# Sliding-window attention: softmax's subtraction, sum and normalisation moved to ScalarE, and VectorE's order staggered by one unit

**Trace summary.** One profiled execution on the slowest core, in us unless ns is written; L12 is line 12 of the kernel. 1 busy time (PEld: TensorE's weight loads), 2 busy tenths in 40 slices (PEclk: granted clock), 3 DMA queues, 4 the chain that ended last, 5 costly groups with the idle time before them and its releaser, 6 DMA issues. The chain is left out here.

```text
span 2477.6 us, 25019 instructions
## 1 busy us (share of the span) xinstructions
PE 2103.3 (85%) x9352; PEld 1681.2 (68%) x9352; DVE 1338.8 (54%) x1405; ACT 908.0 (37%) x972; POOL 570.9 (23%) x283
## 2 busy tenths in 40 slices
PE   4985577779999979788998678698789999999992
PEld 3863477668888857565787456387568778877881
DVE  4328544446556425622501441523659899988984
ACT  3112311223322322401310040311368788877872
POOL 3540000030000004242454314055002222212222
PEclk8997788989999979699999899899899999999996
DMA  3220000026555212122232142331349999999993
GB/s 125 94 78 1 9 1 1 34 85 199 185 196 193 85 68 68 58 68 94 85 102 85 50 154 68 138 116 37 111 151 361 367 368 368 374 364 359 365 338 127
DMA packets 167839, 379.78 MB, mean 153 GB/s; under 512 B 14614, under 2 KB 16437, under 8 KB 167631
## 3 DMA queue, kind: packets, MB, share of 16 engines
q1 hardware_dynamic: 153504, 344.35, 39.2%
q10 hardware_dynamic: 8206, 25.28, 2.9%
q0 software_dynamic: 6048, 9.03, 1.0%
HBM read 351.26 MB, written 40.37 MB: 158 GB/s over the span
## 5 line engine op out<-in xcount | busy, mean ns | idle before, releaser
L2387 DVE TENSOR_TENSOR m_lo<-m_raw,m_hi 128x2048 fp32r<-128x2048 f32 x204 | 458.5, 2286 | 9.7 <-ACT m_hi L2327 9.4
L2327 ACT ACTIVATE m_hi<-m_raw 128x2048 fp32r<-128x2048 f32 x204 | 390.0, 1920 | 109.5 <-DMA m_raw<-in_w_exp_gate_dram 67.5
L252 PE MATMUL ps<-xhi,whi 128*128 128x512 f32 x1000 | 396.9, 397 | 35.9 <-DVE xlo L400 12.5
L229 POOL TENSOR_SCALAR whi<-raw 128x2048 fp32r<-128x2048 f32 (+1 forms) x66 | 124.4, 1885 | 1299.8 <-PE ps L254 1286.6
L253 PE MATMUL ps<-xlo,whi 128*128 128x512 f32 x1000 | 393.2, 393 | 0.0
L254 PE MATMUL ps<-xhi,wlo 128*128 128x512 f32 x1000 | 393.2, 393 | 0.0
L231 POOL TENSOR_TENSOR wlo<-raw,whi 128x2048 fp32r<-128x2048 f32 (+1 forms) x66 | 302.0, 4575 | 5.5
L252 PEld LDWEIGHTS ps<-xhi,whi 128*128 128x128 f32 x1000 | 190.4, 190 | 87.3 <-issue 37.1
L252 PE MATMUL ps<-m_hi,xt_hi 128*128 128x512 f32 x544 | 219.0, 403 | 18.1 <-DVE xt_lo L2392 10.1
L254 PEld LDWEIGHTS ps<-xhi,wlo 128*128 128x128 f32 x1000 | 190.2, 190 | 40.3
L253 PEld LDWEIGHTS ps<-xlo,whi 128*128 128x128 f32 x1000 | 190.9, 191 | 38.7 <-issue 0.2
(11 more groups left out here) (434 smaller groups left out, 3265.0 us busy)
## 6 DMA issues: line engine op xcount, KB each, us to landing
m_raw<-in_w_exp_gate_dram SPq DMA_DIRECT2D x68, 1024.0 KB, 6.4
m_raw<-in_w_exp_up_dram SPq DMA_DIRECT2D x68, 1024.0 KB, 7.1
m_raw<-in_w_exp_down_dram SPq DMA_DIRECT2D x68, 1024.0 KB, 6.7
raw<-in_w_in_dram SPq DMA_DIRECT2D x42, 1024.0 KB, 5.2
ada_w<-in_w_ada_dram ACTq DMA_DIRECT2D x48, 512.0 KB, 4.2
y_rows<-hT SPq DMA_DIRECT2D x39, 512.0 KB, 5.2
raw<-in_w_up_dram SPq DMA_DIRECT2D x16, 1024.0 KB, 5.4
raw<-in_w_down_dram SPq DMA_DIRECT2D x16, 1024.0 KB, 5.0
```

The source lines that it names most:

```text
L229: nc.gpsimd.tensor_scalar(whi[:, s, 0:w], raw[:, r, 0:w], 1.0, 1.0, ALU.mult, ALU.mult).then_inc(split_hi, 1)
L252: nc.tensor.matmul(o, lh, rh, start=start, stop=False)
L2327: nc.scalar.activation(m_hi[s][:], m_raw[s][:], ACT.Copy).then_inc(m_split, 1)
L2387: nc.vector.tensor_tensor(m_lo[s][:], m_raw[s][:], m_hi[s][:].bitcast(F32), ALU.subtract).then_inc(m_low, 1)
```

**Old kernel.**

| What | Value |
|---|---|
| Median of 3 runs | 2486.71 us (2480.3 to 2486.87) |
| The profiled execution: its own time, its span | 2479.46 us, 2477.6 us |
| Busy over the span: TensorE, VectorE, ScalarE, GpSimd | 85%, 54%, 37%, 23% |
| Units of the attention: first mask starts, last mask starts | 198.44 us, 255.87 us (8.20 us each) |
| First normalisation ends, last low part ends | 206.4 us, 270.3 us |
| VectorE in 197.8 to 272.5 us | 56.15 us busy |
| ScalarE in the same stretch | 22.75 us busy |
| Mask of a unit (two instructions) | 1.28 us |
| Maximum, subtraction, sum, normalisation (VectorE) | 1.22 us each |
| Small VectorE operations (128x4) | 0.16 to 0.18 us each |
| Exponential of a unit (ScalarE, 128x1024) | 1.06 us |
| Output copy (ScalarE, 128x256) | 0.37 us |
| Transposes of a unit (TensorE) | 1.09 us at full clock, 1.97 us at half |

**Computes.**

```python
s = jnp.einsum('bnqhgd,bnkhd->bnhgqk', qb, kw).astype(jnp.float32) * scale
s = jnp.where(valid[:, None, None, :, :], s, -jnp.inf)
sink = jnp.broadcast_to(
    sinks.astype(jnp.float32).reshape(1, 1, ATTN_KV_HEADS, ATTN_GROUPS, 1, 1),
    s.shape[:-1] + (1,))
probs = jax.nn.softmax(jnp.concatenate([s, sink], axis=-1), axis=-1)[..., :-1]
o = jnp.einsum('bnhgqk,bnkhd->bnqhgd', probs.astype(v.dtype), vw)
```

**Change tried.** ScalarE does four exponentials of 128x256 with the negated maximum as bias and the sum taken by the accumulator, and four scalings with the reciprocal in place of VectorE's normalisation. VectorE's work on a unit is cut into `top` (mask, maximum, sink, negation, gap) and `bottom` (denominator, reciprocal), and `top(i + 1)` stands ahead of `bottom(i)`. On ScalarE `exps(i + 1)` now stands ahead of the copies of unit i, and `norms(i + 1)` behind them. TensorE's order stays.

```diff
@@ -618,8 +618,10 @@
         sink_in, rope_done = early("sink_in"), early("rope_done")
         sinks = place("sinks", o_at + 5440, [P, AH])
         score_pe, turn_pe, value_pe = early("score_pe"), early("turn_pe"), early("value_pe")
-        soft = Steps(early("soft_dve"), "mask", "max", "sink", "shift", "gap", "sum", "den", "inv", "norm")
+        soft_top = Steps(early("soft_top"), "mask", "max", "sink", "neg", "gap")
+        soft = Steps(early("soft_dve"), "den", "inv")
         soft_act = Steps(early("soft_act"), "exp", "sink")
+        soft_norm = early("soft_norm")
         turn_act, att_hi, att_lo = early("turn_act"), early("att_hi"), early("att_lo")
         AU = [(n, g) for n in range(TT) for g in range(AKV)]
         with phase() as block:
@@ -657,7 +659,7 @@
                 def scores(i):
                     n, g = AU[i]
                     if i >= 2:
-                        pe.wait_ge(*soft.at("mask", i - 2))
+                        pe.wait_ge(*soft_top.at("mask", i - 2))
                     for j in range(4):
                         h = 4 * g + j
                         r = slice(AHD * (h % 2), AHD * (h % 2) + AHD)
@@ -670,7 +672,7 @@
                 for i, (n, g) in enumerate(AU):
                     if i + 1 < len(AU):
                         scores(i + 1)
-                    pe.wait_ge(*soft.at("norm", i))
+                    pe.wait_ge(soft_norm, i + 1)
                     if i >= 1:
                         pe.wait_ge(turn_act, 2 * i)
                     for j in range(4):
@@ -709,9 +711,11 @@
                     nc.vector.tensor_tensor(dst, rope_c[:, t % 2, :], rope_s[:, t % 2, :], ALU.add).then_inc(rope_done, 1)
                 dve.wait_ge(rope_done, 7)
                 dve.wait_ge(sink_in, 16)
-                for i, (n, g) in enumerate(AU):
+
+                def top(i):
+                    n, g = AU[i]
                     s, v = att_s[:, i % 2], att_v[:, i % 2]
-                    row_max, gap, esink, total, den, inv = (v[:, 4 * q:4 * q + 4] for q in range(6))
+                    row_max, gap, neg = v[:, 0:4], v[:, 4:8], v[:, 24:28]
                     dve.wait_ge(score_pe, i + 1)
                     if i >= 2:
                         dve.wait_ge(turn_pe, 2 * i - 2)
@@ -722,23 +726,29 @@
                         ins = nc.vector.scalar_tensor_tensor(dst, src, AHD ** -0.5,
                                                              windows[:, min(n, 1)].unsqueeze(1).to_broadcast([P, 2, 2 * P]),
                                                              ALU.mult, ALU.add)
-                    ins.then_inc(soft.sem, 1)
-                    dve.wait_ge(*soft.at("mask", i))
-                    nc.vector.tensor_reduce(row_max, s, AX, ALU.max).then_inc(soft.sem, 1)
-                    dve.wait_ge(*soft.at("max", i))
-                    nc.vector.tensor_tensor(row_max, row_max, sinks[:, 4 * g:4 * g + 4], ALU.max).then_inc(soft.sem, 1)
-                    dve.wait_ge(*soft.at("sink", i))
-                    nc.vector.tensor_tensor(s, s, row_max.unsqueeze(2).to_broadcast([P, 4, 2 * P]), ALU.subtract).then_inc(soft.sem, 1)
-                    nc.vector.tensor_tensor(gap, sinks[:, 4 * g:4 * g + 4], row_max, ALU.subtract).then_inc(soft.sem, 1)
+                    ins.then_inc(soft_top.sem, 1)
+                    dve.wait_ge(*soft_top.at("mask", i))
+                    nc.vector.tensor_reduce(row_max, s, AX, ALU.max).then_inc(soft_top.sem, 1)
+                    dve.wait_ge(*soft_top.at("max", i))
+                    nc.vector.tensor_tensor(row_max, row_max, sinks[:, 4 * g:4 * g + 4], ALU.max).then_inc(soft_top.sem, 1)
+                    dve.wait_ge(*soft_top.at("sink", i))
+                    nc.vector.tensor_scalar(neg, row_max, -1.0, None, ALU.mult).then_inc(soft_top.sem, 1)
+                    nc.vector.tensor_tensor(gap, sinks[:, 4 * g:4 * g + 4], row_max, ALU.subtract).then_inc(soft_top.sem, 1)
+
+                def bottom(i):
+                    v = att_v[:, i % 2]
+                    esink, total, den, inv = (v[:, 4 * q:4 * q + 4] for q in range(2, 6))
                     dve.wait_ge(*soft_act.at("exp", i))
-                    nc.vector.tensor_reduce(total, s, AX, ALU.add).then_inc(soft.sem, 1)
-                    dve.wait_ge(*soft.at("sum", i))
                     dve.wait_ge(*soft_act.at("sink", i))
                     nc.vector.tensor_tensor(den, total, esink, ALU.add).then_inc(soft.sem, 1)
                     dve.wait_ge(*soft.at("den", i))
                     nc.vector.reciprocal(inv, den).then_inc(soft.sem, 1)
-                    dve.wait_ge(*soft.at("inv", i))
-                    nc.vector.tensor_tensor(s, s, inv.unsqueeze(2).to_broadcast([P, 4, 2 * P]), ALU.mult).then_inc(soft.sem, 1)
+
+                top(0)
+                for i in range(len(AU)):
+                    if i + 1 < len(AU):
+                        top(i + 1)
+                    bottom(i)
                     if i >= 1:
                         att_low(dve, i - 1)
                 att_low(dve, len(AU) - 1)
@@ -746,13 +756,25 @@
             @block.scalar
             def _(act):
                 def exps(i):
-                    v = att_v[:, i % 2]
-                    act.wait_ge(*soft.at("shift", i))
-                    nc.scalar.activation(att_s[:, i % 2], att_s[:, i % 2], ACT.Exp).then_inc(soft_act.sem, 1)
-                    act.wait_ge(*soft.at("gap", i))
+                    s, v = att_s[:, i % 2], att_v[:, i % 2]
+                    act.wait_ge(*soft_top.at("neg", i))
+                    for j in range(4):
+                        ins = nc.scalar.activation(s[:, j, :], s[:, j, :], ACT.Exp, bias=v[:, 24 + j:25 + j], accum_out=v[:, 12 + j:13 + j])
+                    ins.then_inc(soft_act.sem, 1)
+                    act.wait_ge(*soft_top.at("gap", i))
                     nc.scalar.activation(v[:, 8:12], v[:, 4:8], ACT.Exp).then_inc(soft_act.sem, 1)
+
+                def norms(i):
+                    s, v = att_s[:, i % 2], att_v[:, i % 2]
+                    act.wait_ge(*soft.at("inv", i))
+                    for j in range(4):
+                        ins = nc.scalar.activation(s[:, j, :], s[:, j, :], ACT.Identity, scale=v[:, 20 + j:21 + j])
+                    ins.then_inc(soft_norm, 1)
                 exps(0)
+                norms(0)
                 for i in range(len(AU)):
+                    if i + 1 < len(AU):
+                        exps(i + 1)
                     for half in range(2):
                         act.wait_ge(turn_pe, 2 * i + half + 1)
                         if i >= 2:
@@ -760,7 +782,7 @@
                         nc.scalar.activation(att_t[:, i % 2, 4 * half:4 * half + 4, :],
                                              ps[:, 4 + half, :].rearrange("p (a n) -> p a n", n=P), ACT.Copy).then_inc(turn_act, 1)
                     if i + 1 < len(AU):
-                        exps(i + 1)
+                        norms(i + 1)
                     act.wait_ge(value_pe, i + 1)
                     nc.scalar.activation(att_slot(xhi, i), att_out(i), ACT.Copy).then_inc(att_hi, 1)
 
```

**Effect.** The kernel now needs 0.96% more time.

The changed kernel took 2510.05 us, the median of 4 runs (2501.76 to 2513.95), against 2486.79 us before: 1.0096 times as long, with a 95% interval of 1.0063 to 1.0128, or 23 us slower. The profiled execution took 2501.76 us, its span is 2499.9 us, 22.3 us longer than the span before.

The account below looks back on a forecast made before the run. A loop through three engines' queues was to bound the attention stage: 206.8 us, plus 80 for six turns, plus 13, ending near 300 instead of 270.3. So 2486.7 grows by 29 to 2515 us, range 2504 to 2525.

Parts of the forecast that it names:

- ring through three queues: In the attention stage, TensorE, VectorE and ScalarE queue orders close a loop per unit: 11.8 us full clock, 14.1 half, 13.3 expected.
- busy sums: Engine work per attention unit: VectorE drops to some 4 us, ScalarE about 5.8 us; by these alone the change wins.
- Output copy and exponentials: ScalarE, after one unit's normalisation: copying its output and doing the next unit's four exponentials, 2.8 us.
- Copies of the transposes: ScalarE, behind the next unit's exponentials: two copies that the values matmuls need, 1.1 us.
- Values: TensorE's values matmuls of a unit, behind ScalarE's copies: 1.6 us at full clock or 2.9 at half.
- Scores: TensorE's scores matmuls for unit i+2, issued behind values(i): 1.1 us at full clock or 2.1 at half.
- Mask to reciprocal: VectorE: top(i+2) 3.2 us (mask 1.28, maximum 1.22, three small ones), then bottom(i+1) 0.4 us.
- Normalisation: ScalarE's four 256-wide scalings of a unit by the reciprocal, closing the loop: 1.5 us.
- The clock: TensorE in the attention stage: no more full clock than before (mean 0.70), so a unit takes 13.3 us.
- The sum: Attention stage: first normalisation ends about 206.8 us, plus 80 and 13 us; ends near 300 instead of 270.3, 29 later.
- The six rings: Attention stage, after the first normalisation: six turns of the loop through the queues add 80 us.
- The other side: Attention units: queue loop doesn't bind, ScalarE sets about 6.3 us a unit, saving some 15 us: 2472 us; faster 0.03.

**Why the prediction was right, and where its terms were off.**

The prediction was 2515 us, 29 us slower; measured were 2510.05 us and 23 us, inside its range of 2504 to 2525.

**The cause: a ring through three queues.** The prediction said that VectorE's denominator stands behind the next unit's mask, that this mask needs scores which TensorE issues only behind this unit's values, and that the values need copies which ScalarE makes only behind the next unit's exponentials. So the end of one normalisation leads to the end of the next through all three queues. The runs show it. With ScalarE's and VectorE's new work in the old order of the queues the kernel took 2485.44 us, no different from before; with the new order and the old work it took 2523.91 us; with the new work and VectorE's stagger, but ScalarE's queue in the old order, it took 2508.42 us. And with one edit in TensorE's queue, scores two units ahead, the changed kernel took 2477.64 us. So the main cause of the loss is VectorE's stagger against a score queue only one unit deep: each unit became one serial chain of 13.1 us where it had been one of 8.2. The part of the ring that lies in ScalarE's queue matters little: with the exponentials put back behind the copies the ring closes through the transposes, and the unit is 12.37 us. The Trainium skill ("PSUM — Partial Sum Buffer", section Engine vs sequencer instructions) says that the queues of ScalarE and VectorE are strictly first in, first out, and that matmuls start and complete in program order. By that rule nothing ready can pass what waits, and the trace agrees: the denominator's inputs were ready at 220.8 us and it ran at 229.70.

**The busy sums misled, as the prediction said.** By busy time the change is a gain: in the stage VectorE fell from 56.15 to 28.61 us, ScalarE rose from 22.75 to 42.15, and the fullest engine of a window of 100 us, TensorE, was busy for 50.35. None of that sets the end. Both sums were taken somewhat high: some 4 us of VectorE a unit, where 28.61 us over eight units are 3.6, and 5.8 us of ScalarE, where the 40.34 us between the first mask and the last low part are 5.0.

**The terms of the ring.** At the half clock the prediction had 14.1 us, of which 0.1 us for handovers; a turn in the trace has 13.31, from start to start, with the handovers inside the terms:

| Term | Predicted, half clock | Measured |
|---|---|---|
| Output copy and exponentials | 2.8 us | 2.32 us (218.40 to 220.72) |
| Copies of the transposes | 1.1 | 1.11 |
| Values | 2.9 | 2.81 |
| Scores | 2.1 | 2.13 |
| Mask to reciprocal | 3.6 | 3.33 |
| Normalisation | 1.5 | 1.61 |

The term that was mis-sized most is the first. The four exponentials start 0.49 us apart with their accumulator reads, where the four together had been put at 2.4 us, 0.60 each, and the output copy was counted whole, 0.37 us, though the next exponential starts 0.26 us behind it. In the term from mask to reciprocal, VectorE's small operation on the gap, 0.16 us, overlaps its neighbours.

**The clock.** The prediction took a mix of full and half clock, from the mean of 0.70 in the stage before, and so 13.3 us for a unit; the mean was 13.12, but by another way. In four of the last five intervals all matmuls ran at half clock and the unit took 13.3 us; only the one from 266.70 to 279.05 us was 12.35 us, where the scores took 1.14 us, at full. The clock that was granted where TensorE worked is lower than the stage's mean of 0.62 suggests. In one turn, in the columns of the stage's row (the clock is the number behind the five pairs), without matmuls, with the transposes, and with values and scores:

```profile
226.80:230.00 3.20, 0.00 (x0) 0.00 (x0) 3.06 (x8) 0.00 (x0) 0.00 (x0) 1.00 0.00 0
231.85:233.82 1.97, 1.97 (x8) 1.57 (x8) 0.42 (x1) 1.97 (x8) 0.00 (x0) 0.50 0.00 0
235.14:240.04 4.90, 4.89 (x24) 3.67 (x24) 0.00 (x0) 0.00 (x0) 0.00 (x0) 0.50 0.00 0
```

A ring that was 0.8 us too long and a clock taken too high cancelled in part, and that was luck. The clock is not the main cause: with values and scores at their full-clock times (1.58 and 1.13 us in place of 2.88 and 2.08) the measured turn would by an estimate still be 11.1 us, against 8.2 before.

**The sum.** The stage was to end near 300 us and ended at 295.0, 24.7 us later than before and not 29. The first scalings were to end at 206.8 us, as the first normalisation was said to do before (it ended at 206.4), and ended at 205.8, of which 0.6 us is an earlier start of the stage. The six rings were to add 80 us and added 78.3 (the scalings of the seventh unit end at 284.08 us). The stretch behind them, last exponentials to output, was to take 13 us and took 11.0; its last values ran at full clock, in 1.58 us. That the length passes to the end held nearly: 22.3 of 24.7 us arrived in the profiled execution. Where 1.1 us of the rest went is seen, but its cause wasn't tried: the first decay operations of the next stage start 23.6 us later than before (318.8 and 295.2 us). That stage's first 16 matmuls took 8.80 us before, at a granted clock of 0.81, and 7.13 us after, at 1.00.

**The other side.** The way to a faster kernel, units bound by ScalarE's work at some 6.3 us and 2472 us in all, needed that the ring not bind. It did bind in the change as written. With scores two units ahead it doesn't, and there the figure was near: units of 6.3 to 7.4 us and 2477.64 us. But that was not by the mechanism named, since ScalarE still waited 12.1 us for VectorE's reciprocals in that kernel; the shortest of its units, 6.28 us, is a ring of scalings, transposes, and mask to reciprocal.

**What to carry to other kernels.**

When one engine's queue is staggered by a unit, look whether the queues that feed it run as far ahead. Walk the order of each engine from one unit to the next, look for a path that comes back to its start one unit later, and add its durations; where that sum is more than the busiest engine's work, it is the least time of a unit. Here the moved work needed one edit in a third engine's queue to turn a loss of 23 us into a gain of 9 us. A large new wait in the profile (here 47.6 us of VectorE on the scores, where it had been 1.3) is a sign to look for such a ring.

**What the runs showed of the hardware.**

- An exponential of 128x256 with bias and accumulator takes 0.495 us and its accumulator read 0.188 us, yet the next one starts 0.49 us behind: the read costs some 0.09 us in a row of them, as scalings of the same size without it start 0.40 us apart.
- The mean granted clock of a stage can hide what its matmuls got. In one turn of the changed kernel it was 1.00 over 3.2 us without a matmul and 0.50 over both stretches of matmuls beside it, while the stage's mean was 0.62. The values of a unit took 1.58 us at the full clock and 2.88 at the half one.
- Over the stage the mean granted clock was 0.79 with units of 6.7 us (scores two units ahead), 0.70 with 8.2 (before) and 0.71 with 8.0 (the new work in the old order). It was lower with the long units, 0.59 with 12.4 (exponentials behind the copies), 0.62 with 13.1 (the changed kernel) and 0.65 with 13.8 (the old work in the new order), but among these it does not follow the length.
